# A mixture-of-experts block on one core: routing stage in f32r, and another order of work at the end of short expert items

## The diff under test

In the last dense stage VectorE adds the router's bias and finds the best experts for each 128 tokens as they come, where the routing stage did it for all. In the routing stage the matrices of the counts and of the map become f32r. The gate is carried as a high and a low part, so that the map has three columns for each item where it had two, and the second map, of the last 32 slots, is made with 128 columns of weights where it had 32. A scan replaces eight additions. The experts' biases are no longer split by GpSimd and ScalarE into three bf16 parts, but by ScalarE and VectorE into two f32r parts. The item table is made before the map. GpSimd gathers the first item's rows in the routing stage. VectorE's splits of the first two units move from the routing stage to the start of the expert stage, where now one unit comes ahead of the rows and four come behind. In short items, ScalarE and VectorE take the first half of the next rows ahead of unit 11's low part (unit 12's high part), and the last activations and the other half of the rows ahead of the low parts of units 12 to 14 (high parts of 13 to 15); TensorE turns the activations and these rows after down 0 where it did after down 1. Long items keep their order.

```diff
+                def pick(t):
+
+                    if t == 0:
+                        dve.wait_ge(r_in, 64)
+                    dve.wait_ge(logit_done, t + 1)
+                    nc.vector.tensor_tensor(logits[:, t, :], ps[:, 6 + t % 2, 0:NE], br[:, :], ALU.add
+                                            ).then_inc(picked, 1)
+                    dve.wait_ge(picked, 3 * t + 1)
+                    nc.vector.max(k.best[:, t, :], logits[:, t, :]).then_inc(picked, 1)
+                    dve.wait_ge(picked, 3 * t + 2)
+                    nc.vector.max_index(k.besti[:, t, :], k.best[:, t, :], logits[:, t, :]).then_inc(picked, 1)
...
+                    if router is not None and t >= 3:
+                        pick(t - 3)
...
+                    for t in range(TT - 2, TT):
+                        pick(t)
...
-                            last = nc.tensor.matmul(ps[:, 6, (t - 2) * NE:(t - 1) * NE], ht[:, (t - 2) % 2, kk, :],
+                            last = nc.tensor.matmul(ps[:, 6 + t % 2, 0:NE], ht[:, (t - 2) % 2, kk, :],
...
-        worth = sb("worth", [P, Q, 2, ITEMS])
+        worth = sb("worth", [P, Q, 3, ITEMS], f32r)
...
-        in_off = sb("in_off", [P, Q, CAP])
+        in_off = sb("in_off", [P, Q, CAP], f32r)
...
+                V.tensor_tensor(some_member[:, 0], hot[:, :, 0, :], hot[:, :, 1, :], ALU.add)
+                step(V.tensor_tensor(some_member[:, 1], hot[:, :, 2, :], hot[:, :, 3, :], ALU.add))
+                step(V.tensor_tensor(member[:, :, :], some_member[:, 0], some_member[:, 1], ALU.add))
...
-                step(V.memset(base[:, 0, :], 0.0))
-                for t in range(TT):
-                    step(V.tensor_tensor(base[:, t + 1, :], base[:, t, :], total[:, t, :], ALU.add))
-                step(V.tensor_tensor(pos[:, :, :], before, base[:, 0:TT, :], ALU.add))
...
+                dve.wait_ge(mm_done, 1)
+                total = ps[:, 1, 0:TT * NE]
+                step(V.tensor_tensor_scan(base[:, :, :].rearrange("p e t -> p (e t)"),
+                                          keep_sum[:, :, :].rearrange("p e t -> p (e t)"), total, 0.0, ALU.mult, ALU.add))
...
-                pk = pick[:, :, :, :]
-                pk3 = pk.rearrange("p t j e -> p (t j) e")
-                for j in range(TOPK):
-                    step(V.tensor_tensor(pick[:, :, j, :], hot[:, :, j, :], pos[:, :, :], ALU.mult))
...
+                step(V.tensor_tensor(pick[:, :, :, :], hot[:, :, :, :], bc(pos[:, :, :], (P, TT, TOPK, NE), 2), ALU.mult))
...
                     wide, narrow = (P, Q // 4, CAP), (P, Q // 4, ITEMS)
-                    V.tensor_tensor(in_off[:, q4, :], bc(count_row[:, :], wide, 1), bc(off4, wide, 2), ALU.is_equal)
+                    V.tensor_tensor(in_off[:, q4, :], bc(count_row[:, :], wide, 1), bc(off[:, q4], wide, 2), ALU.is_equal)
                     step(V.tensor_tensor(in_item[:, q4, :], bc(count_row[:, 0:ITEMS], narrow, 1),
-                                         bc(item4, narrow, 2), ALU.is_equal))
-                    V.tensor_tensor(worth[:, q4, 0, :], in_item[:, q4, :], bc(tok4, narrow, 2), ALU.mult)
-                    step(V.tensor_tensor(worth[:, q4, 1, :], in_item[:, q4, :], bc(gate4, narrow, 2), ALU.mult),
-                         f"worth{h}")
...
+                                         bc(itemj[:, q4], narrow, 2), ALU.is_equal))
+                    for p, value in enumerate((tokid[:, q4], gate_hi[:, q4].bitcast(f32), gate_lo[:, q4])):
+                        last = V.tensor_tensor(worth[:, q4, p, :], in_item[:, q4, :], bc(value, narrow, 2), ALU.mult)
+                    step(last, f"worth{h}")
...
-                for u in range(SOME_LO):
-                    split_lo(u)
...
+                dve.wait_ge(mm_done, 4)
+                for b, n_at, at in ((0, BLOCK, 0), (1, REST, BLOCK - REST)):
+                    token, hi, lo = (ps[at:at + n_at, 2 + b, c * ITEMS:(c + 1) * ITEMS] for c in range(3))
...
-                step(V.tensor_copy(k.sel[:, :], ps[0:3 * NE, 4, 0:P]))
+                                                in1=spare[0:n_at, :, b], op0=ALU.add, op1=ALU.add), f"rows{b}")
+                for b, n_at, at in ((0, BLOCK, 0), (1, REST, BLOCK - REST)):
+                    token, hi, lo = (ps[at:at + n_at, 2 + b, c * ITEMS:(c + 1) * ITEMS] for c in range(3))
+                    step(V.tensor_copy(spare[0:n_at, :, b], hi))
+                    step(V.tensor_tensor(k.slot_gate[0:n_at, :, b], lo, spare[0:n_at, :, b], ALU.add))
+                step(V.tensor_copy(k.sel[:, :], ps[:, 4, 0:P]))
+                dve.wait_ge(b_hi, 2)
+                dve.wait_ge(blank, 3)
+                step(V.tensor_tensor(k.bias[NE:2 * NE, 2 * D:3 * D], b_down_row[:, :],
+                                     k.bias[0:NE, 2 * D:3 * D].bitcast(f32), ALU.subtract))
...
+                for b, n_at in ((0, BLOCK), (1, REST)):
+                    pool.wait_ge(v, marks[f"rows{b}"])
+                    nc.gpsimd.indirect_dma_start(
+                        out=k.xg[0:n_at, b, :], out_offset=None, in_=k.h_rows,
+                        in_offset=bass.IndirectOffsetOnAxis(ap=k.rows[0:n_at, 0, b:b + 1], axis=0)
+                    ).then_inc(k.x_first, 16)
...
-                    for b, at in ((0, slice(0, BLOCK)), (1, slice(BLOCK, CAP))):
-                        last = nc.tensor.matmul(ps[0:at.stop - at.start, 2 + b, 0:2 * ITEMS], in_off[:, q, at],
+                    for b, at in ((0, slice(0, BLOCK)), (1, slice(REST, CAP))):
+                        last = nc.tensor.matmul(ps[:, 2 + b, 0:3 * ITEMS], in_off[:, q, at],
                                                 worth[:, q, :, :].rearrange("p a b -> p (a b)"), start=(q == 0),
                                                 stop=(q == Q - 1))
...
                 nc.scalar.activation(ex[:, :, :], rel[:, :, :], ACT.Exp).then_inc(ex_done, 1)
+                split_hi(0)
                 act.wait_ge(b_in, 32)
-                act.wait_ge(b_sorted, 1)
-                for u in range(RAW):
-                    split_hi(u)
-                    if u < 3:
-                        biases(u)
+                nc.scalar.copy(k.bias[0:NE, 0:2 * D].rearrange("p (f two c) -> p f two c", two=2, c=P),
+                               k.b_raw.rearrange("p (f c two) -> p f two c", two=2, c=P)).then_inc(b_hi, 1)
+                nc.scalar.copy(k.bias[0:NE, 2 * D:3 * D], b_down_row[:, :]).then_inc(b_hi, 1)
...
                 act.sem_inc(hi_done, RAW)
-                split_hi(act, 0, RAW)
                 for q in range(4):
                     x_hi_part(act, 0, q)
+                split_hi(act, 0, RAW)
...
+                                if c == 3:
+                                    x_hi_part(act, i + 1, 0)
+                                    x_hi_part(act, i + 1, 1)
...
-                                split_hi(act, i, 2 * c + 7)
-                        x_hi_part(act, i + 1, 0)
-                        x_hi_part(act, i + 1, 1)
+                                if c < 3:
+                                    split_hi(act, i, 2 * c + 7)
                         if nb == 2:
+                            x_hi_part(act, i + 1, 0)
+                            x_hi_part(act, i + 1, 1)
                             a_hi_part(act, i, 3, nb)
-                        split_hi(act, i, 14)
-                        split_hi(act, i, 15)
-                        if nb == 1:
+                            split_hi(act, i, 14)
+                            split_hi(act, i, 15)
+                            x_hi_part(act, i + 1, 2)
+                            x_hi_part(act, i + 1, 3)
+                        else:
                             a_hi_part(act, i, 3, nb)
-                        x_hi_part(act, i + 1, 2)
-                        x_hi_part(act, i + 1, 3)
+                            x_hi_part(act, i + 1, 2)
+                            x_hi_part(act, i + 1, 3)
+                            for u in (13, 14, 15):
+                                split_hi(act, i, u)
                         split_hi(act, i, 16)
...
-                dve.sem_inc(lo_done, SOME_LO)
-                for u in range(SOME_LO, RAW + 1):
-                    split_lo(dve, 0, u)
+                pairs = "p (f two c) -> p f two c"
+                for c in range(2):
+                    rows, cols = slice(c * D, (c + 1) * D), slice(c * 4, (c + 1) * 4)
+                    V.tensor_tensor(bias[NE:2 * NE, rows].rearrange(pairs, two=2, c=P),
+                                    k.b_raw.rearrange("p (f c two) -> p f two c", two=2, c=P)[:, cols],
+                                    bias[0:NE, rows].rearrange(pairs, two=2, c=P).bitcast(f32), ALU.subtract
+                                    ).then_inc(bias_lo, 1)
+                split_lo(dve, 0, 0)
                 for q in range(4):
                     x_lo_part(dve, 0, q)
+                for u in range(1, RAW + 1):
+                    split_lo(dve, 0, u)
...
                                 activated(c, BLOCK)
```

(103 more changed lines are left out.)

160 lines of the change are left out of this document (71 added, 89 removed).

## The program it belongs to

```python
logits = (h @ w_router).astype(jnp.float32) + b_router.astype(jnp.float32)
top_val, top_idx = lax.top_k(logits, TOP_K)
gates = jax.nn.softmax(top_val, axis=-1).astype(h.dtype)
...
gu = xe @ w_gate_up[e] + b_gate_up[e]
g = jnp.minimum(gu[:, 0::2], SWIGLU_LIMIT)
up = jnp.clip(gu[:, 1::2], -SWIGLU_LIMIT, SWIGLU_LIMIT)
glu = g * jax.nn.sigmoid(g * SWIGLU_ALPHA)
return ((up + 1.0) * glu) @ w_down[e] + b_down[e]
...
return jnp.zeros_like(h).at[row_tok].add(yb * row_gate[:, None])
```

## Where the time went without the edit

| what | us |
|---|---|
| time, median of 3 runs (2750.06 to 2750.94) | 2750.07 |
| the profiled execution, its own time | 2749.06 |
| its span in the trace | 2747.2 |
| TensorE matmuls busy, over the span | 2514.8 (92%) |
| VectorE busy, over the span | 1785.7 (65%) |
| ScalarE busy, over the span | 1529.1 (56%) |
| logits biased, routing begins | 1053.0 |
| all slots mapped, last matmul of the map over | 1125.1 |
| GpSimd issues the gather of the first item's rows | 1135.2 |
| TensorE begins to turn these rows | 1140.5 |
| first expert matmul | 1145.9 |

### One profiled run, no edit

The page is one execution under the profiler, slowest core; times in us unless marked ns, Lnnn a source line. Parts: engine busy times, 40 slices in busy tenths (PEclk is TensorE's granted clock), DMA queues, the critical chain, the costliest instruction groups (busy, mean ns, idle before and its releaser), DMA issues. The chain is left out here.

```text
span 2747.2 us, 40535 instructions
## 1 busy us (share of the span) xinstructions
PE 2514.8 (92%) x13520; PEld 2085.5 (76%) x13521; DVE 1785.7 (65%) x2491; ACT 1529.1 (56%) x2052; POOL 328.7 (12%) x325
## 2 busy tenths in 40 slices
PE   5999799959989895799999999999999999999993
PEld 4888655538876584578888898799789889978782
DVE  3231388653313426478788878888787887888884
ACT  4111488733123423266677766766776667677774
POOL 0000144300000002100101111111101101111110
PEclk9999899969999995699999999999999999999996
DMA  5111000016220132488899888988997898889894
GB/s 161 47 59 49 1 1 1 1 54 199 77 69 1 64 123 90 156 251 290 253 314 307 271 284 265 349 261 256 307 308 252 252 319 243 260 281 333 287 325 169
DMA packets 362309, 521.31 MB, mean 190 GB/s; under 512 B 13569, under 2 KB 306433, under 8 KB 362210
## 3 DMA queue, kind: packets, MB, share of 16 engines
q1 hardware_dynamic: 351058, 481.36, 52.9%
q0 software_dynamic: 11184, 39.07, 6.0%
HBM read 483.29 MB, written 37.10 MB: 189 GB/s over the span
## 5 line engine op out<-in xcount | busy, mean ns | idle before, releaser
L1535 ACT CAST first_w_hi<-w_raw 128x2048 fp32r<-128x2048 f32 x256 | 518.7, 2049 | 51.1 <-PE ps L1936 50.8
L1898 PE MATMUL ps<-e_x_parts,first_w_hi 128*128 128x320 f32 x1824 | 476.8, 348 | 0.0
L1898 PEld LDWEIGHTS ps<-e_x_parts,first_w_hi 128*128 128x128 f32 x1824 | 344.4, 189 | 0.2
L1541 DVE TENSOR_TENSOR e_more_lo<-w_raw,first_w_hi 128x2048 fp32r<-128x2048 f32 x130 | 297.1, 2286 | 0.0
L1541 DVE TENSOR_TENSOR e_more_lo<-e_more_raw,e_more_hi 128x2048 fp32r<-128x2048 f32 x129 | 294.5, 2283 | 1.4 <-ACT e_more_hi L1535 1.4
L1541 DVE TENSOR_TENSOR first_w_lo<-w_raw,first_w_hi 128x2048 fp32r<-128x2048 f32 x128 | 292.7, 2286 | 0.0
L1896 PE MATMUL ps<-e_x_parts,first_w_lo 128*128 128x160 f32 x1216 | 291.3, 240 | 1.2 <-DVE e_x_parts L1566 1.2
L1535 ACT CAST e_more_hi<-e_more_raw 128x2048 fp32r<-128x2048 f32 x130 | 255.1, 1972 | 61.5 <-PE ps L1936 53.4
L1896 PE MATMUL ps<-e_x_parts,e_more_lo 128*128 128x160 f32 x1216 | 288.2, 237 | 0.0
L1896 PEld LDWEIGHTS ps<-e_x_parts,first_w_lo 128*128 128x128 f32 x1216 | 234.3, 193 | 1.6 <-issue 1.6
L1896 PEld LDWEIGHTS ps<-e_x_parts,e_more_lo 128*128 128x128 f32 x1216 | 232.0, 191 | 0.0
(11 more groups left out here) (341 smaller groups left out, 5719.9 us busy)
## 6 DMA issues: line engine op xcount, KB each, us to landing
w_raw<-in_w_gate_up_dram SPq DMA_DIRECT2D x196, 1024.0 KB, 5.8
e_more_raw<-in_w_gate_up_dram SPq DMA_DIRECT2D x66, 1024.0 KB, 5.4
w_raw<-in_w_down_dram SPq DMA_DIRECT2D x64, 1024.0 KB, 6.0
e_more_raw<-in_w_down_dram SPq DMA_DIRECT2D x64, 1024.0 KB, 5.8
w_raw<-in_w_in_dram SPq DMA_DIRECT2D x12, 1024.0 KB, 5.3
w_raw<-in_w_xkv_dram SPq DMA_DIRECT2D x8, 1024.0 KB, 5.4
mix_y<-in_x_dram SPq DMA_DIRECT2D x8, 512.0 KB, 4.6
w_raw<-in_w_out_dram SPq DMA_DIRECT2D x4, 1024.0 KB, 5.1
```

What stands on the lines that cost most here:

```text
L1535: nc.scalar.copy(dst, src).then_inc(hi_done, 1)
L1541: nc.vector.tensor_tensor(dst, src, hi.bitcast(f32), ALU.subtract).then_inc(lo_done, 1)
L1898: last = nc.tensor.matmul(bank, w_hi[s][:, tile], xp[:, kk, :], start=False, stop=(kk == KT - 1), skip_group_check=True)
```

## Forecast, written ahead of the run

TensorE was taken to bound the expert items, and a serial chain the stretch from logits to first expert matmul. 2750 - 39 (routing) + 2 (first item) - 20 (short items) = 2693 us, range 2677 to 2710.

## Measured

The edit saved 2.4% of the run time.

The changed kernel takes 2684.83 us (median, 2683.79 to 2686.88) against 2750.09 us for the kernel before in the same runs: a ratio of 0.9763, with a 95% interval of 0.9746 to 0.978. That is 65.3 us less. The forecast was 2693 us, with a range of 2677 to 2710.

What follows compares the result with a forecast made beforehand.

Steps and rivals of the forecast that it cites:

- the routing chain: Between the logits and the first expert matmul: a serial chain gets shorter, first expert matmul at about 1107 us, 39 us gained.
- the short items: Ends of the 13 short expert items: nearly all of TensorE's 24.7 us of waits should go; 20 us taken.
- a loss of 2 in the first item: First expert item: the later low parts of its rows may cost it 2 us.
- the price of the map: Map on TensorE: f32 matmuls at 0.31 us become one f32r pass of 0.12 to 0.16, ending near 1094 instead of 1125.1.
- The steps ahead of the map: VectorE's small steps in routing shrink: first quarter of the map's inputs ready at about 1075 us instead of 1085.6.
- From the gather to the first matmul: From the gather's issue to the first expert matmul: 10.7 us before, 12.5 allowed, as VectorE has bias parts and one weight split.
- The price foreseen for weights split last: Items behind the 13 short ones wait for two splits and their late loads, about 5 us each or 65 us.
- the prediction's way to be slower: Late weight splits cost the short items' successors 65 us, routing gains at most 55, giving 2760 us; slower had chance 0.03.

## Afterwards

### Why the prediction was right, and where its reasons were not

The forecast of 2693 us was 8 us above the 2684.8 measured, inside its range. Its sum had 39 us for the routing chain, 20 for the short items and a loss of 2 in the first item. The traces have 36.9, 22 and a gain of 0.5, and 5.2 us that were not foreseen. One of its reasons, the price of the map, fell, and that term came out near partly by luck.

**The main cause.** The 65.3 us are two parts that add. The routing chain is shorter: with the routing stage changed and the old order of short items the kernel took 2708.6 us instead of 2750.6, 42.1 us less; the traces put 36.9 of it ahead of the first expert matmul and 5.2 in a one-time delay behind it. The new order at the end of short items takes away TensorE's waits for the last activations and the next rows: alone, it made 2726.7 us, 24.0 less. Within the routing chain the largest piece is the map of slots on TensorE, 39.5 us before and 15.3 after. Two things made it long, and both go with a second matmul of only 32 columns of weights in float32: at a clock of 0.50 a matmul took 0.62 us, and the clock never rose. Making that matmul 128 columns of weights wide, in float32 as before, brought a matmul to 0.42 us at the same clock, then the granted clock rose to 1.00 and it was 0.22; the map took 17.8 us, and the kernel went from 2750.1 to 2729.5. By an estimate from these figures the width itself is some 12 us of that and the clock some 9.

**The step that failed: the map's price, taken as one of float32 passes alone.** The prediction took 0.31 us as what a float32 matmul of the map costs, and one f32r pass of 0.12 to 0.16 us as what makes it short; its 128 matmuls would end at 1094 us, and they ended at 1092.6. But the map is 64 matmuls: 0.31 us was one of the two records that a float32 matmul leaves, a matmul took 0.62 us, and an f32r one took 0.23, more than estimated. Half the number and a higher price nearly cancel, and that the end came out within 1.5 us is luck. Nor was the 0.62 us the price of float32: the changed kernel with the map in float32 again took 20.8 us for it and not 39.5 or more, 0.29 us a matmul once the clock was at 1.00. It took 12.1 us more in all, of which 6 are another matter (below). The type does count: at a clock of 0.50 and with both matmuls wide, a float32 matmul took 0.56 us. Wide float32 matmuls or f32r each shorten the map, and once one is taken the other is worth little: f32r with the narrow matmul took 2684.2 us, the same as with the wide one, both at a clock of 0.50. From there on VectorE sets the pace, with a quarter of the inputs each 3.86 us. The page "TensorE: Matmul & The Clock Gate" of the Trainium skill says in its section on the HAM clock gate that the clock is set by how busy the array has been recently. The wide map agrees with it; the narrow one, which by the profile's count was busy for all of its 39.5 us and stayed at 0.50, does not, if busy is read from the profile's rows. Nor does the changed kernel's f32r map, busy for 14.9 of its 15.3 us with both matmuls wide and at 0.50 to its end. So what lets the clock rise is not settled here; only that it rose with the wide float32 matmuls.

**The steps ahead of the map: nearly right.** The forecast was that the first quarter of the map's inputs would be ready at 1075 us instead of 1085.6, since the picks of the experts leave the chain and GpSimd no longer works beside VectorE. It was 1077.3. The picks are 4.6 us of the 8.3 gained; the rest was not taken apart by a run. The steps that had stretched are short: 0.19 us for the gates instead of 1.86, 0.43 for a comparison of 256 columns instead of 2.02. But a cast of 32 columns took 1.78 us while GpSimd cleared the bias tile for 2.68, and VectorE waited 1.64 us for constants that GpSimd makes. The page "SBUF — State Buffer" of the Trainium skill has VectorE and GpSimd share a pair of ports under an exclusive lock, and names casts among the operations that can take it (section on who interferes with whom); by that the cast waits for the clearing to end, and the trace agrees: it ends at 1060.70, the clearing at 1060.66.

**From the gather to the first matmul: undersized.** 12.5 us were allowed, it took 14.9 (1094.10 to 1109.02). VectorE's bias parts (2.35 us) and one weight split (2.29) stand ahead of the rows' low parts, and TensorE waited 3.5 us for these. With this wait the routing chain gave 36.9 us up to the first expert matmul, where 39 were forecast. The 2 us that the first item was to lose were not lost (60.9 us before, 60.4 after).

**The short items: right in size and mechanism.** 20 of 24.7 us of waits were to go. A short item and the one behind it together are some 1.7 us shorter (2.3 less and 0.6 more), 22 us in all; with the old order put back, the waits of 17.3 us were there again, and 23.7 us. The price foreseen for weights split last, waits for weights, did not come; 0.3 us at each short item's end did, for ScalarE, which has four splits ahead of the outputs. What the prediction said in half a sentence, that the down projection behind the rows and activations (down 1) covers their splits, carries the gain: with TensorE's old order, activations turned after down 1, the kernel took 2749.8 us, 41 us more than with the old order on all three engines. ScalarE then idled 2.7 us, its four splits and the outputs came late, and TensorE waited 3.1 us for ScalarE to empty the bank of the outputs, and ran at half clock behind the wait. So the prediction's way to be slower, weights split last making each short item's end 5 us longer, was met in size when TensorE's order was left old, but it came by the outputs and not by the weights. The new order on TensorE is what kept it away.

**Not foreseen: 5.2 us once.** The kernel before loses them ahead of its first short item (43.5 us against 38.3), with TensorE idle for 3.35 us, waiting for nothing that the profile names, and at a clock of 0.55 in the 3 us behind. In eight kernels the delay is there with a float32 map and not with an f32r one, whatever the item order, and with it goes one extra packet of instructions in that gap. The page "Runtime: NRT & Kernel Launch" of the Trainium skill says under instruction fetch mechanics that a taken branch whose target is not in the loaded window forces a fetch before execution goes on; the packet agrees with that. The changed kernel with a float32 map has 128 more instructions in its profile than with an f32r one (40,492 against 40,364). That these move the short items' code to where it is not loaded is argued from this, and was not tried apart.

### What to carry to other kernels

Before a matmul's time is put down to its data type, count the matmuls in the program against the records of the trace, and read the granted clock of their stretch: a busy engine can sit at half clock. Here wider weights and a cheaper type each made the map short, and the two did not add, as VectorE then set the pace. When an engine's order is changed so that long work comes last, change the order of the engine that feeds it as well: half of such a change cost 41 us here, where the whole gained 24, since the splits then stood ahead of the outputs. A wait of 3.1 us on TensorE cost some 5 us here, as the clock fell with it.

### What the runs showed that was not expected

- The map's float32 matmuls with 128 and 32 columns of weights in turn, busy for 39.5 us, never left a clock of 0.50 and took 0.62 us each. With 128 columns in both they took 0.42 us each at the same clock, and 0.22 from 1093 us on, when the clock was at 1.00.
- A float32 map cost 5.5 us more than an f32r one, and another 6 us some 75 us after its end, at the start of the first short item.
- Leaving TensorE's order old under ScalarE's and VectorE's new one cost 65 us, 13 times 5 us, of which 3.1 are the wait that the profile names.
